# Two token pieces of 256 and 288 in place of three of 128, 160 and 256, in a hybrid layer with gathered experts

### Which function is being tuned?

```python
proj = rmsnorm(x, norm_mix) @ w_in            # rg_x, rg_gate, ssd_z, ssd_xbc, ssd_dt, merge
y_a = (rg_lru(causal_conv(rg_x)) * gelu(rg_gate)) @ w_rg_out
y, ssd_h = ssd_chunked(silu(causal_conv(ssd_xbc)), dt, A, h0)      # chunks of 128 tokens, state carried on
y_b = rmsnorm((y + d * xs) * silu(ssd_z), ssd_norm) @ w_ssd_out
x = x + (sigmoid(g_a) * y_a + sigmoid(g_b) * y_b) @ w_out
t = rmsnorm(x, norm_ffn)
# peer(t): per token and head
s = einsum('thsk,hsnk->thsn', (t @ w_q), sub_keys); sv, si = top_k(s, 16)
fv, fi = top_k(sv[..., 0, :, None] + sv[..., 1, None, :], 16)      # 16 of 256 pairs -> expert rows idx
act = gelu(einsum('thkd,td->thk', u_emb[idx], t))
x = x + einsum('thk,thkd->td', softmax(fv) * act, v_emb[idx])
y = rmsnorm(x, norm_final)
```

### Which lines change?

The pieces are now 256 tokens and 288 (256 and the samples). Weights are streamed twice. The eight groups of the first piece run beside the dense work of the second, and its nine groups follow as 8 KB rows. The buffers are laid out anew for 288 columns (offsets not shown); the keys are loaded in each piece after the unit before `ga`; the prompt state is stored before the sample states use its buffer; the value matmuls write 8 rows of output (weights of 8 columns) in place of 32, with a matching selection constant; the two tiles of the first piece are finished together after the eighth group.

```diff
-ZW = GT * GT + GT
+ZQ = 9 * (GT // 4)
+ZW = 4 * ZQ
...
-PIECES = [Piece(0, [0], False), Piece(1, [1], True), Piece(2, [2, 3], False)]
+PIECES = [Piece(0, [0, 1], False), Piece(1, [2, 3], True)]
...
-        xring = [WR[:, 0:INNER], WR[:, INNER:2 * INNER], HNR[:, 0:INNER], SCR[:, 0:INNER], SCR[:, 6656:6656 + INNER], hT,
-                 XR[:, KT * NMAX:KT * NMAX + INNER]] + [EXR[:, i * INNER:(i + 1) * INNER] for i in range(6)]
+        xring = [WR[:, 0:INNER], WR[:, INNER:2 * INNER], HNR[:, 0:INNER], SCR[:, 3072:3072 + INNER], SCE[:, 0:INNER],
+                 XR[:, 2304:2304 + INNER], hT] + [EXR[:, i * INNER:(i + 1) * INNER] for i in range(6)]
...
-        h0 = [XR[:, XB * NMAX:XB * NMAX + INNER], xdt]
+        h0 = [hT, xdt]
...
-                    sp.wait_ge(sc_mm, 4 * p)
+                    sp.wait_ge(h_done, NG * pc.c_end)
+                    sp.dma_start(a["prompt_h"], hT).then_inc(h_stored, 16)
+                    sp.wait_ge(h_stored, 16)
                     sp.dma_start(h0[0], a["sample_h_in"][0]).then_inc(h0_in[0], 16)
...
-                        last = pe.matmul(ps[GT * c:GT * (c + 1), V_BANK + h, :], ZB[:, i % 2, 31 * t + 31:31 * t + 63],
+                        z = ZQ * c + (GT // 4 - 1) * (quad + 1)
+                        last = pe.matmul(ps[GT * c:GT * c + GT // 4, V_BANK + h, :], ZB[:, i % 2, z:z + GT // 4],
                                          vring[(i * GT + t) % VRING][:, 512 * h:512 * (h + 1)],
...
-                pe.matmul(ps[o:o + GT, F_BANK, :], cc("sel"), evac[:, h, :], start=True, stop=True).then_inc(fin_mm, 1)
+                pe.matmul(ps[o:o + GT, F_BANK, :], cc("selq" if i < WIDE else "sel"), evac[:, h, :], start=True, stop=True).then_inc(fin_mm, 1)
...
-                if s == 14 and 2 <= i <= WIDE + 1 and i - 2 in LAST_OF:
-                    token_norm(LAST_OF[i - 2])
+                if s == 14 and i == WIDE + 1:
+                    for tile in FINISH[0:2]:
+                        token_norm(tile)
...
                 act.wait_ge(hn_ready, 16 * (p + 1))
-                if p:
-                    act.wait_ge(idx_ready, 2 * FIRST[p])
-                    for j in range(2):
-                        act.wait_ge(tb_full[j], 64 * ((FIRST[p] + 1 - j) // 2))
```

More of the change, by code:

```diff
@@ L59 @@
 _CONSTS = [("ident", P), ("tri", P), ("mneg", P), ("ones", P), ("tri_s", DEC), ("mneg_s", DEC), ("blk_s", DEC),
-           ("bcol", DEC_B), ("sel", DEC), ("iota", TOPK)]
+           ("bcol", DEC_B), ("sel", DEC), ("selq", DEC), ("iota", TOPK)]
 CCOL, NCON = {}, 0
@@ L99, in dense_steps @@
     for c in pc.chunks:
-        out += [(("ssd", c, 0), 9.0)] + [(("ssd", c, g + 1), 7.0) for g in range(NG)]
+        out += [(("ssd", c, 0), 10.0)] + [(("ssd", c, g + 1), 9.0) for g in range(NG)]
     if pc.samples:
@@ L172, in hybrid_layer @@
         XR = sb("xr", [P, CONVB * NMAX])
-        SCR = sb("scr", [P, 8704])
-        SCR_W = 8704
+        SCR = sb("scr", [P, 9484])
+        HIST = sb("hist", [P, CONVS * DEC_B * PAD])
         hT = sb("hT", [P, INNER])[:]
@@ L177, in hybrid_layer @@
         tbg = sb("tbg", [P, 2, D_MODEL])[:]
-        SCE = sb("sce", [P, 5 * 512])
-        X2E = sb("x2e", [P, 3 * D_MODEL])
+        SCE = sb("sce", [P, 8 * 512])
+        X2E = sb("x2e", [P, 2 * D_MODEL])
         H2E = sb("h2e", [P, 2 * D_MODEL])
@@ L183, in hybrid_layer @@
         squares = evac.rearrange("p h d -> p (h d)")
-        nf = sb("nf", [P, D_MODEL])[:]
+        nf = SCE[:, INNER:INNER + D_MODEL]
         def view(region, at, *shape):
@@ L196, in hybrid_layer @@
         vring = [EXR[:, (URING + i) * D_MODEL:(URING + i + 1) * D_MODEL] for i in range(VRING)]
-        xring = [WR[:, 0:INNER], WR[:, INNER:2 * INNER], HNR[:, 0:INNER], SCR[:, 0:INNER], SCR[:, 6656:6656 + INNER], hT,
-                 XR[:, KT * NMAX:KT * NMAX + INNER]] + [EXR[:, i * INNER:(i + 1) * INNER] for i in range(6)]
-        sw = sb("sw", [P, 2, 4 * GT])[:]
+        xring = [WR[:, 0:INNER], WR[:, INNER:2 * INNER], HNR[:, 0:INNER], SCR[:, 3072:3072 + INNER], SCE[:, 0:INNER],
+                 XR[:, 2304:2304 + INNER], hT] + [EXR[:, i * INNER:(i + 1) * INNER] for i in range(6)]
+        sw = view(SCE, INNER + D_MODEL, 2, 4 * GT)
         for pc in PIECES:
@@ L208, in hybrid_layer @@
             last = pc.p == len(PIECES) - 1
[L209 to L214, removed]
-            pc.spw = len(pc.tiles) * NH + RGB
[L216 to L220, removed]
+            pc.R = pc.X if last else view(SCE, 0, KT, n)
+            pc.keys = view(XR, 2304 if last else 0, HS, NKEYS)
+            pc.sq = view(SCR, 5132, KT, n)
+            pc.rs, pc.gate, pc.tt = SCR[:, 2304:2304 + n], view(SCR, 2592, 2, n), view(SCR, 3168, 2, n)
+            pc.acc, pc.cb = view(SCR, 3744, 2, pc.cbw), view(SCR, 4438, 2, pc.cbw)
+            pc.dt_row = SCR[:, 5132:5132 + n]
+            pc.spw = len(pc.tiles) * NH + RGB
+            pc.sp = [SCR[:, 5420 + i * 104:5420 + i * 104 + pc.spw] for i in range(4)]
+            pc.g2 = view(SCR, 5132, 2, n)
+            pc.tr, pc.ti, pc.ra, pc.rq, pc.rh, pc.g3 = (SCR[:, 5132 + (2 + i) * n:5132 + (3 + i) * n] for i in range(6))
+            pc.wax = view(SCR, 7436, RGB, 2, P)
+            pc.qs = view(SCR, 8204, 4, n)
             pc.x2t, pc.h2t = {}, {}
@@ L223, in hybrid_layer @@
                 if last:
-                    pc.x2t[tile] = SCR[:, 4096 + i * D_MODEL:4096 + (i + 1) * D_MODEL]
-                    pc.h2t[tile] = SCR[:, 2048 + i * D_MODEL:2048 + (i + 1) * D_MODEL]
-                else:
-                    k = FINISH.index(tile)
-                    pc.x2t[tile] = X2E[:, k * D_MODEL:(k + 1) * D_MODEL]
-                    pc.h2t[tile] = H2E[:, k % 2 * D_MODEL:(k % 2 + 1) * D_MODEL]
+                    pc.x2t[tile] = SCR[:, 5132 + i * D_MODEL:5132 + (i + 1) * D_MODEL]
+                    pc.h2t[tile] = SCR[:, i * D_MODEL:(i + 1) * D_MODEL]
+                else:
+                    pc.x2t[tile] = X2E[:, i * D_MODEL:(i + 1) * D_MODEL]
+                    pc.h2t[tile] = H2E[:, i * D_MODEL:(i + 1) * D_MODEL]
             pc.ngr = sum(m // GT for _, _, m in pc.tiles)
             if last:
-                pc.sc = [XR[:, g * 512:(g + 1) * 512] if g < 4 else XR[:, XB * NMAX + (g - 4) * 512:XB * NMAX + (g - 3) * 512]
-                         for g in range(pc.ngr)]
-            else:
-                pc.sc = [SCE[:, g * 512:(g + 1) * 512] for g in range(pc.ngr)]
-            pc.scv = [view(XR, 0, 4, 512), view(XR, XB * NMAX, 4, 512)] if last else \
-                [view(SCE, 0, 4, 512), view(SCE, 4 * 512, pc.ngr - 4, 512)][0:(pc.ngr + 3) // 4]
+                pc.scv = [(2, 0, view(XR, 0, 4, 512)), (3, 0, view(XR, 4352, 4, 512)), (4, 3 * P, view(XR, 6400, 1, 512))]
+            else:
+                pc.scv = [(2, 0, view(SCE, 0, 4, 512)), (3, 0, view(SCE, INNER, 4, 512))]
+            pc.sc = [v[:, g, :] for _, _, v in pc.scv for g in range(v.shape[1])]
         X2T = {tile: v for pc in PIECES for tile, v in pc.x2t.items()}
@@ L247, in hybrid_layer @@
         dam, sd, bm = view(SCR, 5120, DEC_B, NH), dec, wgt
-        h0 = [XR[:, XB * NMAX:XB * NMAX + INNER], xdt]
-        cmask = [SCE[:, 4 * 512:4 * 512 + 256], SCE[:, 4 * 512 + 256:5 * 512], SCR[:, 4736:4992], SCR[:, 5376:5632]]
-        cdec_s = view(XR, CONVB * SAMP.n, DEC_B, NH)
-        hist = view(HNR, KT * SAMP.n, CONVS, DEC_B, PAD)
+        h0 = [hT, xdt]
+        cmask = [SCR[:, 8960:9216], SCR[:, 9216:9472], SCR[:, 4736:4992], SCR[:, 5376:5632]]
+        cdec_s = view(SCR, 8704, DEC_B, NH)
+        hist = view(HIST, 0, CONVS, DEC_B, PAD)
         par, con = sb("par", [P, NPAR]), sb("con", [P, NCON])
@@ L307, in sems @@
             return (sem(n) for n in text.split())
-        ld_c, ld_s, ld_x, ld_hist, ld_keys, ld_wax = sems("ld_c ld_s ld_x ld_hist ld_keys ld_wax")
+        ld_c, ld_s, ld_x, ld_hist, ld_keys, ld_wax, ld_nf = sems("ld_c ld_s ld_x ld_hist ld_keys ld_wax ld_nf")
         unit_done, set_ready, stored = sems("unit_done set_ready stored")
@@ L361, in _ @@
             sp.dma_start(rgh0[:], a["rgh0"]).then_inc(ld_s, 16)
-            sp.dma_start(nf, a["nf"]).then_inc(ld_s, 16)
-            sp.dma_start(PIECES[0].keys, a["keys"]).then_inc(ld_keys, 16)
             for pc in PIECES:
@@ L389, in _ @@
                 sp.dma_start(pc.wax, a["wax"]).then_inc(ld_wax, 16)
-                if last:
-                    sp.wait_ge(h_done, NG * pc.c_end)
-                    sp.dma_start(a["prompt_h"], hT).then_inc(h_stored, 16)
                 for u in range(pc.u0 + U_GB + RINGW, pc.u0 + U_GA + RINGW):
                     refill(u)
-                if p:
-                    sp.wait_ge(unit_done, pc.u0 + U_GA)
-                    sp.dma_start(pc.keys, a["keys"]).then_inc(ld_keys, 16)
+                sp.wait_ge(unit_done, pc.u0 + U_GA)
+                sp.dma_start(pc.keys, a["keys"]).then_inc(ld_keys, 16)
                 for u in range(pc.u0 + U_GA + RINGW, pc.u0 + U_WO + RINGW):
@@ L416, in _ @@
```

(62 more changed lines are left out.)

### What did one profiled run look like?

One profiled execution on the slowest core, in us unless ns is written; L12 is line 12 of the kernel. 1 busy time (PEld: TensorE's weight loads), 2 busy tenths in 40 slices (PEclk: granted clock), 3 DMA queues, 4 the chain that ended last, 5 costly groups with the idle time before them and its releaser, 6 DMA issues.

```text
span 2447.3 us, 30560 instructions
## 1 busy us (share of the span) xinstructions
PE 1681.6 (69%) x10383; PEld 1164.4 (48%) x10383; DVE 1597.2 (65%) x4212; ACT 487.5 (20%) x1444; POOL 933.6 (38%) x840
## 2 busy tenths in 40 slices
PE   7899966668897998967999889972333333233333
PEld 7799866422786876745677667740000000000000
DVE  5634178777468437978566766545278778777864
ACT  3335233200144022232123320210001000000000
POOL 0000001144334443533554455565454444444441
PEclk9999988656998999988999989985666565665656
DMA  6387756279999998965999999998899999999995
GB/s 236 122 272 257 243 166 206 86 275 353 392 378 355 383 409 300 372 224 183 365 379 358 342 383 394 385 362 291 334 395 407 409 421 407 407 409 413 395 409 244
DMA packets 181163, 802.98 MB, mean 328 GB/s; under 512 B 21232, under 2 KB 21488, under 8 KB 145040
## 3 DMA queue, kind: packets, MB, share of 16 engines
q0 software_dynamic: 119808, 570.48, 60.4%
q1 hardware_dynamic: 57312, 219.39, 24.5%
q10 hardware_dynamic: 3888, 11.15, 1.6%
HBM read 779.88 MB, written 12.14 MB: 324 GB/s over the span
## 4 chain that ended last, share of the span: by engine, by line
PE 18%; DMA 16%; DVE 12%; issue 5%; POOL 4%; ACT 1%; POOLq 0%; DVEq 0%; SPq 0%
PE ps L455 9%; DMA s_exr<-in_uv,s_gidx 8%; DVE s_exr L1593 3%; DMA s_scr<-in_uv,s_gidx 3%; PE ps L755 3%; PE ps L738 3%; DMA s_exr<-in_v,s_gidxT 2%; PE ps L438 1%; DMA s_wr<-in_uv,s_gidx 1%; POOL s_exr L1250 1%; POOL s_exr L1230 1%; DMA s_hT<-in_uv,s_gidx 1%; POOL s_exr L1218 1%; DMA s_hnr<-in_uv,s_gidx 1%; DMA s_exr<-in_u,s_gidx 1%
## 5 line engine op out<-in xcount | busy, mean ns | idle before, releaser
L455 PE MATMUL ps<-s_hnr,s_wr 128*128 128x128 f32 (+2 forms) x4224 | 711.5, 327 | 61.3 <-ACT s_hist_p L899 36.5
L455 PEld LDWEIGHTS ps<-s_hnr,s_wr 128*128 128x128 f32 x4224 | 641.7, 197 | 142.4 <-issue 86.6
L1218 POOL DMA_INDIRECT s_exr<-in_u,s_gidx x288 | 311.9, 1083 | 893.6 <-DVE s_act_z L1593 446.8
L1593 DVE CUSTOM_DVE_ANT_0 s_exr<-s_exr,s_tbg 128x1024 f32<-128x1024 f32 x404 | 488.9, 1221 | 206.6 <-DMA s_exr<-in_u,s_gidx 139.6
L1230 POOL DMA_INDIRECT s_exr<-in_v,s_gidxT x288 | 321.7, 1117 | 222.1 <-PE ps L738 108.5
L755 PE MATMUL ps<-s_exr,s_sw 128*32 128x512 f32 x464 | 154.3, 1036 | 198.2 <-DVE s_sw L1622 198.2
L738 PE MATMUL ps<-s_exr,s_zb 128*32 128x512 f32 x1152 | 168.4, 703 | 99.6 <-DMA s_exr<-in_v,s_gidxT 83.3
L1250 POOL DMA_INDIRECT s_exr<-in_uv,s_gidx x116 | 138.4, 1194 | 178.6 <-PE ps L755 122.5
L755 PEld LDWEIGHTS ps<-s_exr,s_sw 128*32 128x32 f32 x464 | 24.7, 156 | 280.3 <-DVE s_sw L1622 215.5
L755 PE MATMUL ps<-s_wr,s_sw 128*32 128x512 f32 x160 | 87.8, 1030 | 66.6 <-DVE s_sw L1622 66.6
L755 PE MATMUL ps<-s_scr,s_sw 128*32 128x512 f32 x160 | 87.8, 1036 | 66.3 <-DVE s_sw L1622 66.3
(11 more groups left out here) (291 smaller groups left out, 2545.9 us busy)
## 6 DMA issues: line engine op xcount, KB each, us to landing
s_wr<-in_wstream SPq DMA_DIRECT2D x360, 512.0 KB, 6.3
s_tbg<-s_h2e ACTq DMA_DIRECT2D x36, 128.0 KB, 7.4
s_exr<-in_u,s_gidx POOLq DMA_INDIRECT x288, 9.0
s_exr<-in_v,s_gidxT POOLq DMA_INDIRECT x288, 9.3
s_xr<-in_sample_h_in SPq DMA_DIRECT2D x4, 1024.0 KB, 7.7
s_scr<-in_sample_h_in SPq DMA_DIRECT2D x4, 1024.0 KB, 6.2
out_sample_h_out<-s_xr SPq DMA_DIRECT2D x4, 1024.0 KB, 6.5
out_sample_h_out<-s_scr SPq DMA_DIRECT2D x4, 1024.0 KB, 7.3
```

The costliest lines, as they stand in the source:

```text
L455: last = pe.matmul(ps[:, o % 2, 0:n], wring[:, slot, k, :], rhs[:, k, :], start=k == 0, stop=k == KT - 1)
L1218: pool.indirect_dma_start(uring[n % URING], None, a["u"], bass.IndirectOffsetOnAxis(ap=gidx[:, i % 2, s:s + 1], axis=0)).then_inc(u_in[n % ...
L1593: dve.tensor_tensor_reduce(out=u, in0=u, in1=tbg[:, i % 2, :], scale=1.0, scalar=0.0, op0=ALU.mult, op1=ALU.add, accum_out=act_z[:, i % 2, ...
```

### How long did it take before?

| | |
|---|---|
| runs | 2448.88, 2444.93, 2449.48 us; median 2448.88 |
| the profiled execution | 2449.13 us, span of the profile 2447.3 us |
| busy share of the span | TensorE 69%, VectorE 65%, GpSimd 38%, ScalarE 20% |
| bytes moved | 802.98 MB, 328 GB/s over the span |
| of them | gathers 570.48 MB, plain loads and stores 219.39 MB |
| largest shares of the chain that ended last | TensorE 18%, DMA 16%, VectorE 12% |

### What was predicted before the run?

The prediction took the kernel as bound first by TensorE, then by the transfers: dense work ends near 1565 us, 899 us of experts follow, sum 2464, with a little for turns 2470 us, range 2428 to 2525.

### Faster or slower?

New time over old: 1.015, so slower.

The changed kernel takes 2482.97 us (median; 2481.17 to 2486.53), the kernel before 2447.69 us in the same comparison. The ratio is 1.015, with a 95% interval of 1.0134 to 1.0166: 35 us slower, and no run of the one kernel lies within the runs of the other (2439.52 to 2454.28 us before). The profiled execution has a span of 2479.9 us, 32.6 us more than before. 737.63 MB were moved in place of 802.98.

What follows compares the result with a forecast made beforehand.

Steps and rivals of the forecast that it cites:

- The first piece ends near 580 us.: First piece, without gathers: from 313.6 us it grows by 204 for weight units, 37 for a chunk, some 25 for other work.
- Convolution, first routing and two chunks take 225 us.: Start of the second piece: convolution units with first routing 115 us, two chunks 110 us, done by 805 us.
- The rest of the piece, 280 MB at 369 GB/s, takes 760 us.: Second piece after its chunks: expert slots, weight units, sample states and lookahead at the transfers' rate; dense work ends near 1565.
- A ninth group after the dense work costs 82 us.: After dense work: one more expert group, 33.5 MB at 411 GB/s, lengthens the 817 us of eight groups to 899.
- One pass of weights, 63 MB, is saved.: Whole kernel: one pass of weights fewer, set against a first piece 267 us longer that leaves transfers half idle.
- The strongest other way: slots start earlier and the transfers stay at 400 GB/s.: Second piece: its rest takes 700 us, the kernel about 2410 us; a faster kernel was given 0.24.

### Why was the prediction right, term by term?

The prediction was 2470 us (2428 to 2525), slower; measured were 2483 us against 2448, slower by a ratio of 1.015.

The main cause, as the runs show it: the first piece, which has no gathers beside it, became 250 us longer, and what its TensorE work takes there reaches the end of the kernel. With 256 columns in place of 128 it ends at 563.3 in place of 313.6 us; TensorE is busy 525 of these 563 us at a granted clock of 0.99, while the transfers move 128 GB/s at a share of 0.38. With half of that piece's matmuls left out, the kernel took 2308 us: the piece became 173 us shorter and the whole 175. Beside the gathers, TensorE's work is cheap in the changed kernel: with half of the second piece's matmuls left out it took 2464 us, 19 us less, though TensorE had 190 us less to do.

Against these 250 us stands a middle stretch, dense work beside gathers, that became 300 us shorter, as bytes (422 to 319 MB) and matmuls (1109 to 813 us busy) left it together. The group of experts that left it came back as 83 us at the end: 250 - 300 + 83 is the loss of 33 us in the profiles. How the 300 us divide between the group, the pass of weights, the 128 columns and the second opening of convolution and chunks that is gone was not separated. So it is not shown what the 128 columns had cost where they stood before. They need not have been cheap there: in the last 469 us of dense work of the kernel before, TensorE was busy 445, and half of the weight loads left out changed nothing.

The steps of the sum:

- *The first piece ends near 580 us.* It ended at 563.3. The mechanism held; the price of a weight unit (eight blocks, 16 matmul instructions) was too high. It was taken from the mean of all 256-column matmuls at L455 before (230 ns, 3.68 us a unit), all of them in the third piece, beside gathers, where the mean granted clock was 0.90 up to 1160 us and 0.96 after it, about 0.94 in all. In the first piece after, eleven units took 38.23 us, 3.48 us each, at a mean clock of 0.99 over the piece:

```profile
185.29 38.23 PE L449 MATMUL ps<-s_hnr,s_wr 128*128 128x256 f32 x176 [2.36 <-issue]
```

- *Convolution, first routing and two chunks take 225 us.* They took 269. This is the one term that was clearly too small: the convolution with routing took 139 in place of 115, the two chunks 130 in place of 110. The third piece of the kernel before had taken 246 us up to the end of its two chunks, at 256 columns in place of 288 and with more gathers beside it: 127 to its first chunk (926.97 to 1053.70), 119 for the two (to 1172.69). So 225 us was below the nearest rows of its trace. The estimate counted the first of them by TensorE's units; over the 269 us after, VectorE was busy 231 and TensorE 190, and the transfers moved only 193 GB/s. The marks before:

```profile
926.97 3.40 PE L480 MATMUL ps<-s_hnr,s_wdt 128*32 128x256 f32 x15 [2.48 <-DVE s_hnr L1290]
...
1053.70 0.64 PE L576 MATMUL ps<-s_DA,s_con 128*128 128x32 f32 x2 [10.31 <-ACT s_xr L903]
...
1172.69 14.08 PE L455 MATMUL ps<-s_hnr,s_wr 128*128 128x256 f32 x64
```

- *The rest of the piece, 280 MB at 369 GB/s, takes 760 us.* From the end of the chunks to the last score it took 746. The size came out nearly right, though both of its factors were a little high: by the windows about 267 MB moved there, at a mean of 358 GB/s. The reason given, transfers at their rate, was half of it. With half of the weight loads left out the kernel took 2469 us, 14 less, with half of the matmuls 19 less, and with both 57 less, at 2426 us. TensorE (busy 552 of the last 634 us) and the transfers (share 0.97) held that stretch together; why both gave no more than 57 was not taken apart.
- *A ninth group after the dense work costs 82 us.* The stretch grew from 818.3 to 900.9, by 82.6. There the gathers are alone: 411 GB/s at a share of 1.01, as before the change.
- *One pass of weights, 63 MB, is saved.* It was named and not counted as a gain of its own. For half a pass the record bears this out: in the kernel before, half of the loads of the third piece left out (31.5 MB) changed nothing: 2443 us, ratio 0.9992 (0.9971 to 1.0013).
- *The strongest other way: slots start earlier and the transfers stay at 400 GB/s.* The transfers moved 366 GB/s over the last 634 us. Putting more slots early, by doubling the weight of the convolution and chunk steps in the slot table, left the time at 2484 us: the second chunk began 57 us later. Each slot brings a dot product to VectorE, which was busy 85% of the time up to there, and for which TensorE waits in the chunks (40 us in all in the changed kernel); that this is why the chunk came later fits, and was not tested alone.

The terms were off by -17, +44, -14 and +2 us. They partly cancelled, so it was luck that the total came nearer than its parts; with a forecast of only 22 us more than before, the direction hung on that as well. That the first piece would cost its full time was not luck: a run shows it.

The Trainium skill, "Perfetto Trace Analysis", section "Optimization Strategy", says that a kernel whose most contended engine changes over time may gain from interleaving those regimes. This trace agrees from the other side: the change took dense work out from beside the gathers and lost 35 us, though it moved 65 MB less. The same page, section "Identifying the Most-Contended Engine", says to optimize the most contended engine first. In the stretch beside the gathers that gave little by itself: with half of the weight loads of the second piece left out 14 us were gained, with half of its matmuls 19 us, with both 57.

### What carries over to other kernels?

Before merging passes to save loads, look at which work then stands without a partner: here dense work alone cost nearly its full time (173 us of 194), while beside gathers 190 us of TensorE work were worth 19. Price both places by leaving the work out, in the kernel as it stands too, before counting on the difference. Where two resources both fill most of a stretch (here 0.87 and 0.97 of it), relieving one may give almost nothing; ask what leaves with both. And before spreading slots earlier, ask whether the engine that serves them is the one that the dense work waits for.

### What did the runs show of the hardware that was not expected?

The busy share of the transfers is not a measure of their rate. The experts' 8 KB rows alone moved 411 GB/s (1.01), 4 KB rows beside 512 KB weight units 366 GB/s (0.97), and beside 256 KB units 337 GB/s (0.91). That would be 407, 377 and 370 GB/s at a full share. And TensorE was granted less clock when it had less to do: with half of the second piece's matmuls left out the mean granted clock over its dense work from 945 us on fell from 0.92 to 0.81 (a mean over times at its two levels, 1.2 and 2.4 GHz), and over the first piece with half of its matmuls left out from 0.99 to 0.95.
